# Reversed columns in the split matmuls, and rounded-weight rings 256 bytes further on

### What does this kernel compute?

```
for layer in range(2):
    m = pool_nsa_mixer(x, ...) if layer == 0 else rglru_mixer(x, ...)   # x @ w_in ... @ w_out
    x = layer_norm(ALPHA * x + m, ...)
    c = memory_cross_attention(x, mem, wq, wkv, wo)                      # 4 heads, 256 memory tokens
    x = layer_norm(ALPHA * x + c, ...)
    h = x @ w_up                                                         # 1024 -> 2 x 2816
    f = (silu(h[..., :2816]) * h[..., 2816:]) @ w_down
    x = layer_norm(ALPHA * x + f, ...)
```

### What was edited?

The moving operand and the PSUM output of every split product are addressed with their columns in reverse order, so that column n of the output still comes from column n of the moving operand, and is handled as the 512th, 511th, ... The same is done in the two-pass scores. The stationary operand is addressed as before. And w_hi and w_lo begin 256 bytes further on than before; another 256 bytes behind them leave the remainder modulo 512 of the tiles behind as it was.

```diff
         w_raw, _ = place("w_raw", [P, RING, COLS], F32)
+        cur[0] += 256
         w_hi, _ = place("w_hi", [P, RING, COLS], F32R)
         w_lo, _ = place("w_lo", [P, RING, COLS], F32R)
+        cur[0] += 256
         k_mem, o_k = place("k_mem", [P, KT, MEM], F32)
...
                 for n, (i, j) in enumerate(((0, 0), (0, 1), (1, 0))):
                     lhsT, rhs = (w[i], x[j]) if w_first else (x[j], w[i])
-                    last = nc.tensor.matmul(outp, lhsT, rhs, start=(clear and k == 0 and n == 0),
+                    last = nc.tensor.matmul(outp[:, ::-1], lhsT, rhs[:, ::-1], start=(clear and k == 0 and n == 0),
                                             stop=(k == steps - 1 and n == 2), skip_group_check=True)
...
                     for k_ in (kT_hi, kT_lo):
-                        last = nc.tensor.matmul(ps[:, b0 + hh % 2, c0:c0 + w], qT[:, hh, qb * P:(qb + 1) * P],
-                                                k_[:, BRANCHES.index(b), hh // GROUP, :w], start=False,
+                        last = nc.tensor.matmul(ps[:, b0 + hh % 2, c0:c0 + w][:, ::-1], qT[:, hh, qb * P:(qb + 1) * P],
+                                                k_[:, BRANCHES.index(b), hh // GROUP, :w][:, ::-1], start=False,
                                                 stop=(k_ is kT_lo), skip_group_check=True)
```

### What did one profiled run look like?

One profiled execution on the slowest core, in us unless ns is written; L12 is line 12 of the kernel. 1 busy time (PEld: TensorE's weight loads), 2 busy tenths in 40 slices (PEclk: granted clock), 3 DMA queues, 4 the chain that ended last, 5 costly groups with the idle time before them and its releaser, 6 DMA issues.

```text
span 1485.9 us, 21216 instructions
## 1 busy us (share of the span) xinstructions
PE 1465.3 (99%) x7750; PEld 1227.6 (83%) x7750; DVE 563.9 (38%) x948; ACT 607.4 (41%) x1224; POOL 667.9 (45%) x530
## 2 busy tenths in 40 slices
PE   8999999999999999999999999999999999999998
PEld 7888888888898888888888867788888888888886
DVE  2754883833751101100123499674453101101014
ACT  3346764344343323332234398635433323323221
POOL 5543225233464454444447534543244454444452
PEclk9999999999999999999999999999999999999999
DMA  9332114221253333332234413222133333233222
GB/s 251 93 91 65 48 51 148 73 85 55 92 173 94 91 106 93 96 101 95 97 106 130 142 55 113 100 93 100 39 110 107 93 100 99 86 105 99 96 96 92
DMA packets 115714, 147.04 MB, mean 99 GB/s; under 512 B 20535, under 2 KB 74161, under 8 KB 115633
## 3 DMA queue, kind: packets, MB, share of 16 engines
q1 hardware_dynamic: 115312, 145.87, 31.8%
q0 software_dynamic: 320, 0.08, 0.0%
HBM read 143.80 MB, written 2.10 MB: 98 GB/s over the span
## 4 chain that ended last, share of the span: by engine, by line
PE 90%; DVE 5%; ACT 2%; issue 1%; POOL 1%; DMA 1%; SPq 0%; DVEq 0%; ACTq 0%
PE ps L660 82%; PE ps L665 4%; PE ps L916 1%; PE ps L870 1%; DVE h L1814 1%; POOL w_lo L623 1%; DVE y_lo L1497 1%; DMA x_res<-in_x 1%; DVE h L1821 0%; DVE ib L1805 0%; PE ps L971 0%; DVE h L1788 0%; ACT w_hi L1115 0%; PE ps L822 0%; ACT k_hi L1406 0%
## 5 line engine op out<-in xcount | busy, mean ns | idle before, releaser
L623 POOL TENSOR_TENSOR w_lo<-w_raw,w_hi 128x512 fp32r<-128x512 f32 (+2 forms) x468 | 602.2, 1295 | 788.9 <-ACT w_hi L1115 787.1
L1115 ACT ACTIVATE w_hi<-w_raw 128x512 fp32r<-128x512 f32 (+2 forms) x468 | 280.1, 612 | 543.2 <-PE ps L660 522.1
L660 PE MATMUL ps<-fm_hi,w_hi 128*128 128x512 f32 (+1 forms) x1112 | 421.8, 379 | 1.7 <-POOL w_lo L623 1.6
L660 PE MATMUL ps<-fm_hi,w_lo 128*128 128x512 f32 (+1 forms) x1112 | 419.2, 377 | 0.0
L660 PE MATMUL ps<-fm_lo,w_hi 128*128 128x512 f32 (+1 forms) x1112 | 419.1, 377 | 0.0
L660 PEld LDWEIGHTS ps<-fm_hi,w_hi 128*128 128x128 f32 x1112 | 209.2, 188 | 41.8 <-POOL w_lo L623 2.6
L660 PEld LDWEIGHTS ps<-fm_lo,w_hi 128*128 128x128 f32 x1112 | 209.2, 188 | 38.7 <-issue 0.7
L660 PEld LDWEIGHTS ps<-fm_hi,w_lo 128*128 128x128 f32 x1112 | 209.2, 188 | 38.8
L1952 DVE TENSOR_TENSOR gf<-silu,ps 128x512 f32<-128x512 f32 x44 | 28.3, 684 | 414.9 <-ACT silu L1464 397.8
L1696 DVE SCALAR_TENSOR_TENSOR x_res<-x_res,ps 128x512 f32<-128x512 f32 x48 | 31.4, 685 | 274.2 <-PE ps L660 188.8
L660 PE MATMUL ps<-w_hi,g_hi 128*128 128x512 f32 x288 | 112.0, 389 | 0.0
(11 more groups left out here) (286 smaller groups left out, 2152.4 us busy)
## 6 DMA issues: line engine op xcount, KB each, us to landing
w_raw<-in_f_w_up SPq DMA_DIRECT2D x352, 128.0 KB, 2.1
w_raw<-in_f_w_down SPq DMA_DIRECT2D x88, 256.0 KB, 2.5
w_raw<-in_x_wkv SPq DMA_DIRECT2D x48, 256.0 KB, 3.1
w_raw<-in_o_w_in SPq DMA_DIRECT2D x40, 256.0 KB, 2.6
w_raw<-in_x_wq SPq DMA_DIRECT2D x32, 256.0 KB, 2.7
w_raw<-in_x_wo SPq DMA_DIRECT2D x32, 256.0 KB, 2.8
w_raw<-in_e_w_in SPq DMA_DIRECT2D x24, 256.0 KB, 3.0
w_raw<-in_o_w_out SPq DMA_DIRECT2D x20, 256.0 KB, 2.8
```

The source lines that it names most:

```text
L623: nc.gpsimd.tensor_tensor(lo[:, :n], w_raw[:, c % RING, :n], hi[:, :n].bitcast(F32), ALU.subtract).then_inc(w_split, 1)
L660: last = nc.tensor.matmul(outp, lhsT, rhs, start=(clear and k == 0 and n == 0), stop=(k == steps - 1 and n == 2), skip_group_check=True)
L1115: nc.scalar.activation(w_pair(c)[0][:, :n], w_raw[:, s, :n], ACT.Copy).then_inc(w_rounded, 1)
```

### What were the times without the change?

| | us |
|---|---|
| median of 3 runs | 1486.46 |
| lowest, highest run | 1486.43, 1488.71 |
| span of the profiled execution | 1485.9 |
| TensorE matmuls busy | 1465.3 (99%) |
| TensorE weight loads busy | 1227.6 (83%) |
| GpSimd busy | 667.9 (45%) |
| ScalarE busy | 607.4 (41%) |
| VectorE busy | 563.9 (38%) |

### What was expected?

TensorE, busy 99% of the span, was taken as the bound. Taking 1.6 ns off each of 4680 passes (7.5 us), plus about 2.5 us from narrower and rarer forms, turned 1486.5 into 1476.5 us, range 1450 to 1491.

### Faster or slower?

Slower: a run takes 1.9% more time than it did.

The changed kernel takes 1516.5 us (median of 4 runs, 1516.08 to 1516.83) beside 1487.21 us before (4 runs): the ratio is 1.0192, with a 95% interval of 1.0179 to 1.0204. It is slower by 1.9%, some 29 us. The profiled execution has a span of 1514.5 us, against 1485.9.

The account below looks back on a forecast made before the run.

Parts of the forecast that it names:

- TensorE bounds the kernel, and the engines that fill the moved rings are off the path: Whole kernel: TensorE is busy 99% of the span; ScalarE waits 522 of its 543 idle us for TensorE.
- 13 ns of each pass are not column time: In each 512-column matmul pass, 12.9 ns beyond streaming, perhaps SBUF reads meeting; an eighth, 1.6 ns, removed gives 7.5 us.
- A cost of a pass and not of a column: In TensorE matmuls, 256 columns also show about 13 ns beyond their 106.7 ns stream, so the extra is per pass.
- The strongest way to the other side: In each TensorE pass, backward reading or writing costs some 2 ns more, giving 1496 us; slower had chance 0.23.

### Why the kernel became slower, and why the prediction was wrong

The forecast was 1476.5 us, in a range of 1450 to 1491, a gain of 10 us; the measured time is 1516.5 us, a loss of 29.

The main cause is shown by one run: with only the moving operand read backward, the output written forward and all tiles in their old places, the kernel took 1518.31 us, 1.0203 times the kernel before (1.0186 to 1.0221). With only the output written backward it took 1487.64 us (1.0001), and with only the rings moved by 256 bytes 1487.43 us (0.9996). So the change's whole loss, 1487.21 to 1516.5 us, comes from TensorE reading its moving columns from SBUF in descending order. In a steady stretch a 512-column pass then starts 233.3 ns after the last instead of 226.7 ns, and 6.4 ns later on the mean over the whole trace. The two changed places hold 5216 such passes, TensorE is busy 99% of the span, and so 6.4 ns a pass are 33.4 us, of which narrower passes and shorter waits give some back.

Point by point:

- *TensorE bounds the kernel, and the engines that fill the moved rings are off the path.* Right. That is why a few nanoseconds of one instruction became 29 us: busy time rose by 31.4 us and the span by 28.6 us.
- *13 ns of each pass are not column time, and may be two reads that meet in SBUF, which direction or the 256 bytes could change.* This is the step that failed. The remainder was measured (226.7 ns against 213.3 ns for 512 columns at 2.4 GHz, with a granted clock of 1.00), but its cause was a guess, and an eighth of it, 1.6 ns a pass, was booked as a gain of 10 us in all. The sum held no term for a cost of the backward read itself, and that cost is what was measured: 6.4 ns a 512-column pass. With the rings alone moved, the spacing (226.9 ns) and the time (1487.43 us) stayed where they were, so the move by 256 bytes reaches no part of the 13 ns. And when the blocks of 64 columns were read from last to first, forward inside, the kernel took 1487.85 us (1.0002): the overall direction of travel plays no part either. Whether weight load and moving read meet in SBUF at all stays open.
- *A cost of a pass and not of a column.* This fits the forward read at the two widths that it was read from: 119.6 ns for 256 columns and 226.9 for 512, 107.3 ns apart, where 256 columns at full clock are 106.7 ns. It doesn't reach further down: the few passes with 128 columns stand 112 ns apart, in both kernels, and not 66. It doesn't fit the backward read either: 118.4 and 233.4 ns, 115 ns apart. Drawn through these two widths, a backward column would cost 0.45 ns instead of 0.42, and the rest of a pass some 3 ns instead of 12. That is an estimate and not shown; by it a 128-column pass would have become about 5 ns shorter, and it did not. What is measured is a difference that grows with width: in the scores' low-part passes, listed durations are 2 ns less at 256 columns, 3 more at 384 and 6 more at 512.
- *The strongest way to the other side: a backward read costs some 2 ns a pass, since neighbouring words are no longer read together; 1496 us.* Right in that the backward read costs, and wrong in its size: it was priced at a third of the 6.4 ns that a 512-column pass lost. The backward write costs nothing, and no run shows whether reads are paired. This way was given 0.23, less than half the 0.50 of a gain, and the range, which ended at 1491 us, left it out.

What in the backward read costs was narrowed by two more kernels. With the blocks of 64 columns in rising order and the columns backward inside each, the time was 1517.46 us (1.0199), the whole loss. Together with the 1487.85 us of the opposite form, this shows that the loss comes with descending steps between neighbouring words. How the reader loses the time is not shown. The form with blocks has 504 such steps in a 512-column pass (8 x 63) and the whole reversal 511, so a cost for each step would part them by only 0.1 ns; both passes stand 233.4 ns apart, which cannot tell such a cost from one for each small group of columns. A plain cost for each step is not the whole account, since it would have lengthened the 256-column passes, which became 1.2 ns shorter. Every slow form also begins its read at the last word of its columns or of a block, and every fast one at a first word; no kernel read upward from such a place. That the loss is the same with one such start in a pass and with eight speaks against a price of the start, but does not rule it out.

The Trainium skill has a rule that bears on this, in Advanced Engine Details and Errata, section Memory Cachelines: SBUF has lines of 16 bytes, and a stream that meets each line at least twice runs at full rate. A backward float32 stream meets each line four times before it leaves it, so by that rule it would lose nothing; here it loses 6.4 ns in a 512-column pass, and the measurement decides. The same section of the Trainium skill says that any non-contiguous pattern in PSUM slows matmuls significantly. Writing neighbours in descending order did not: 1487.64 us, ratio 1.0001.

### What carries over to other kernels?

Let the moving operand of a matmul run in ascending addresses, above all with 512 columns. If an order has to be turned, turn it in the output pattern, which was free here, or by blocks of 64 float32 columns, which was free too (smaller blocks were not tried). And do not book a gain from an unexplained remainder of an instruction: a measured 13 ns says how much there is, not that a given edit can reach it; where the profile says that one engine is busy 99%, even the small rival that acts on each of its instructions deserves a place in the range.

### What did the runs show of the hardware that was not expected?

- A backward fp32r read of the moving columns is not uniformly slower: 256-column passes start 118.4 ns apart instead of 119.6, and 512-column passes 233.4 instead of 226.9. Why the narrow ones gain is open.
- A backward write of the output into PSUM costs nothing (ratio 1.0001, 443 passes in 100 us as before).
- Whether the moving and stationary tiles begin at the same remainder modulo 512 bytes or 256 bytes apart makes no difference to the spacing of 512-column passes: 226.9 ns forward and 233.4 ns backward, with the shift and without it. The times agree: 1487.43 us forward with the shift; backward 1516.5 us with it and 1518.0 us without it, with overlapping intervals of 1.0179 to 1.0204 and 1.0186 to 1.0220. Other offsets were not tried.
